# Attention logits of two heads issued as a pair of products with 64 contraction rows

## What was changed

`q_padded`, its clears and copies and its semaphore are gone. At each even i the program issues the logits of heads i and i+1 together. The products of the two heads take 64 rows each: head i the partitions 0 to 63 of `q_T` and `k_T`, head i+1 the partitions 64 to 127. They alternate, and write into different PSUM banks. An odd i issues no logits. PE waits for the maximum of head i-1 before the pair, where it waited for that of head i-2 before each head's logits. Nothing else of the loop changes on any engine.

```
@@ POOL
-            def clear_queries(i):
-                link(g.memset(QZ[i][:, :, :], 0.0))
-
-            def pad_queries(t):
-                wait(pool, s_logits, H * (t - 1))
-                for r in range(2):
-                    rs = slice(64 * r, 64 * r + 64)
-                    last = g.tensor_copy(QZ[t % 2][rs, :, :].rearrange("p (k r) n -> p k r n", r=2)[:, :, r, :],
-                                         QT[rs, :, 128 * t:128 * t + 128])
-                last.then_inc(s_queries_padded, 1)
-                pool.wait_ge(s_queries_padded, t + 1)
...
                 if p_ == 3:
                     g.memset(ZERO[:, :], 0.0).then_inc(s_zero, 1)
-                    clear_queries(0)
-                    pool.wait_ge(s_z_T_stored, NTURN)
-                    pad_queries(0)
-            pool.wait_ge(s_block_products, 3 * KB)
-            clear_queries(1)
-            for t in range(1, TP):
-                pad_queries(t)
             pool.wait_ge(s_smp_out_turned, BATCH_S)
@@ PE
             for i in range(TP * H + 3):
-                if i < TP * H:
+                if i < TP * H and i % 2 == 0:
                     t, h = divmod(i, H)
                     hp, n = h // 2, 128 * (t + 1)
-                    if h == 0:
-                        pe.wait_ge(s_queries_padded, t + 1)
-                    wait(pe, s_max_done, i - 1)
+                    wait(pe, s_max_done, i)
                     for k0 in range(0, n, 512):
                         m = min(512, n - k0)
-                        last = mm(PS[:, 2 * (i % 2) + k0 // 512, 0:m], QZ[t % 2][:, h, :], KT[:, hp, k0:k0 + m],
-                                  start=True, stop=True)
-                    last.then_inc(s_logits, 1)
+                        for r in range(2):
+                            rs = slice(HD * r, HD * r + HD)
+                            last = mm(PS[:, 2 * r + k0 // 512, 0:m], QT[rs, hp, 128 * t:128 * t + 128],
+                                      KT[rs, hp, k0:k0 + m], start=True, stop=True)
+                            if k0 + m == n:
+                                last.then_inc(s_logits, 1)
```

More of the change, by code:

```diff
@@ L176, in build @@
     OD = sb("attn_out_sample", [128, 2, 128], R6 + 18432 + 16384 + 7680)
-    QZ = [sb(f"q_padded_{i}", [128, H, 128], a) for i, a in enumerate((A0, R6 + 40960))]
     assert R6 + 18432 + 16384 + 8704 <= END
@@ L347, in build @@
     s_gate_a_loaded = [sem(f"gate_a_loaded_{i}") for i in range(2)]
-    s_queries_padded = sem("queries_padded")
     s_smp_out_turned = sem("smp_out_turned")
```

## What the kernel has to compute

```
score = sum_h w[t,h] * relu(q_idx[t,h] . k_idx[s])        # picks 256 keys for each query
logits = q . k_sel * HEAD_DIM ** -0.5                     # for each of 8 heads, HEAD_DIM = 64
logits = where(valid, logits, -inf)
p = softmax(logits)
out = p @ v_sel
```

## Baseline

| | |
|---|---|
| median of 3 runs | 1838.76 us |
| profiled execution, span from first to last instruction | 1838.4 us |
| PE busy | 1607.0 us (87%) |
| DVE busy | 825.6 us (45%) |
| ACT busy | 537.5 us (29%) |
| POOL busy | 441.6 us (24%) |

### Its profile

How to read it: one execution, slowest core, us unless ns; L and a number is a source line. 1 busy time by engine, 2 the same in 40 slices (tenths; PEclk the granted TensorE clock), 3 DMA queues, 4 the chain that set the end, 5 groups by cost and what they waited for, 6 DMA issues and landing times.

```text
span 1838.4 us, 24783 instructions
## 1 busy us (share of the span) xinstructions
PE 1607.0 (87%) x9886; PEld 1409.3 (77%) x9886; DVE 825.6 (45%) x1555; ACT 537.5 (29%) x1056; POOL 441.6 (24%) x482
## 2 busy tenths in 40 slices
PE   6988899999589988899999989999993499999920
PEld 5944699999567776799899889999993377777710
DVE  4048399999944443224455541114264011211117
ACT  4256222111155433204656530003111121111025
POOL 2700297422100000133343332332201200000045
PEclk8989999999899999999999999999997699999965
DMA  5100111222550007431111111116005687877645
GB/s 172 33 7 1 52 36 59 63 91 83 158 167 1 24 1 252 154 113 38 47 32 46 44 29 47 41 41 226 27 1 191 212 260 229 261 252 233 195 133 193
DMA packets 135785, 195.16 MB, mean 106 GB/s; under 512 B 14644, under 2 KB 88884, under 8 KB 135680
## 3 DMA queue, kind: packets, MB, share of 16 engines
q1 hardware_dynamic: 130496, 174.83, 30.2%
q0 software_dynamic: 5184, 18.88, 3.0%
HBM read 144.48 MB, written 49.20 MB: 105 GB/s over the span
## 4 chain that ended last, share of the span: by engine, by line
PE 66%; DVE 22%; DMA 3%; POOL 3%; ACT 3%; issue 2%; SPq 0%; POOLq 0%; DVEq 0%; ACTq 0%
PE psum L492 11%; PE psum L493 11%; PE psum L494 11%; PE psum L1209 9%; PE psum L1230 6%; DVE compare_out L1731 5%; DVE psum L1731 5%; PE psum L1066 4%; PE psum L1054 3%; PE psum L1028 2%; PE psum L1075 2%; PE psum L932 2%; DVE scores L1692 1%; PE psum L1201 1%; PE psum L1126 1%
## 5 line engine op out<-in xcount | busy, mean ns | idle before, releaser
L492 PE MATMUL psum<-x_hi,ring_hi 128*128 128x384 f32 x768 | 259.2, 337 | 0.5 <-ACT v L1366 0.5
L493 PE MATMUL psum<-x_hi,ring_lo 128*128 128x384 f32 x768 | 256.7, 334 | 0.0
L494 PE MATMUL psum<-x_lo,ring_hi 128*128 128x384 f32 x768 | 256.7, 334 | 0.0
L822 POOL CAST ring_hi<-ring_raw 128x512 fp32r<-128x512 f32 x88 | 65.0, 738 | 566.8 <-PE psum L494 394.8
L1209 PEld LDWEIGHTS psum<-expert_rows_T,w_gate_up 128*128 128x128 f32 x1024 | 169.1, 192 | 8.5 <-issue 8.5
L492 PE MATMUL psum<-w_hi,x_hi 128*128 128x256 f32 x576 | 169.3, 294 | 5.0 <-DVE channel_vectors L1637 3.7
L1209 PE MATMUL psum<-expert_rows_T,w_gate_up 128*128 128x192 f32 x1024 | 171.0, 329 | 0.7 <-ACT expert_rows_T L1562 0.7
L493 PE MATMUL psum<-w_hi,x_lo 128*128 128x256 f32 x576 | 164.7, 286 | 0.0
L494 PE MATMUL psum<-w_lo,x_hi 128*128 128x256 f32 x576 | 164.5, 286 | 0.0
L492 PEld LDWEIGHTS psum<-x_hi,ring_hi 128*128 128x128 f32 x768 | 144.2, 188 | 1.7 <-ACT v L1366 0.7
L493 PEld LDWEIGHTS psum<-x_hi,ring_lo 128*128 128x128 f32 x768 | 144.2, 188 | 1.1
(11 more groups left out here) (322 smaller groups left out, 3200.4 us busy)
## 6 DMA issues: line engine op xcount, KB each, us to landing
w_gate_up<-in_w_gate_up SPq DMA_DIRECT2D x16, 2048.0 KB, 8.9
ring_raw<-in_w_in SPq DMA_DIRECT2D x64, 256.0 KB, 3.0
w_down<-in_w_down SPq DMA_DIRECT2D x16, 1024.0 KB, 6.3
x_by_expert<-zeros SPq DMA_DIRECT2D x32, 384.0 KB, 5.2
expert_rows<-x_by_expert SPq DMA_DIRECT2D x16, 768.0 KB, 11.0
y_by_expert<-expert_out SPq DMA_DIRECT2D x16, 768.0 KB, 7.4
w_raw<-in_w_in SPq DMA_DIRECT2D x16, 512.0 KB, 4.5
k_cache<-in_cache_k SPq DMA_DIRECT2D x8, 1024.0 KB, 8.1
```

Source lines behind the costliest of these rows:

```text
L492: nc.tensor.matmul(out, ah, bh, start=first, stop=False)
L493: nc.tensor.matmul(out, al, bh, start=False, stop=False)
L494: return nc.tensor.matmul(out, ah, bl, start=False, stop=last)
L822: link(g.tensor_copy(RHI[:, p_ % 2, :, :], RRAW[:, p_ % 2, :, :]))
```

## Measured

New time over old: 1.0049, so close to no change.

The changed kernel takes 1847.58 us (median of 4 runs, 1846.92 to 1852.0), the kernel before 1839.64 us (4 runs, 1838.23 to 1840.95): ratio 1.0049 with the interval 1.0034 to 1.0063. It is slower by about 0.5%. The forecast was 1841.1 us, and "no change" had the larger chance (0.50, against 0.36 for slower). The measured time lies in the range given (1835 to 1858), but outside the forecast's own 1837 to 1845. It falls among the times of the rival of dearer shape changes or a low clock in tiles 0 and 1 (1845 to 1851).

What follows compares the result with a forecast made beforehand. It took PE to bound the loop's larger tiles, with ACT's copy exposed after the change. Pair cycles +3.0, once-a-tile work +0.3 and POOL -0.95 gave +2.35 us, so a 1841.1 us median, range 1835 to 1858.

Steps and rivals of the forecast that it cites:

- the rival of dearer shape changes or a low clock in tiles 0 and 1: Rival for the loop: 0.32 us per shape change, or longer low clock in tiles 0 and 1; 1845 to 1851 us, chance 0.14.
- Side by side: Logits on PE: a pair of heads costs one head's 1.72 us in tile 7, 31 us less PE work in all.
- The exposed copy: Before an even head's values PE waits for ACT's copy; in tile 7, 1.35 of 1.72 us saved come back.
- PE's sum: Rival for the loop: no exposed copy, cycle 7.30 us in tile 7; 1821 us, chance 0.07.
- The change of shape: Each pair on PE pays for switching to 64 rows and back: 0.13 us in and 0.15 us out.
- The row of 32 columns: Sample attention's return from 32 columns to 128, used as nearest evidence: 0.15 us for one change of array shape.
- The term for the turned output: In tiles 4 to 7 PE's turned output falls into the new gap before values: 0.43 us each, -1.7 in all.
- once a tile: Turned output on PE and DVE's low part, done once per tile, together add 0.3 us.
- DVE's low part: Low part and odd head's copy must fit beside one pair's logits, delaying the next maximum: 2.0 us over seven tiles.
- Tiles 0 and 1: Loop's first tiles, priced like tile 3 at +0.15 us per pair, called the least certain.
- POOL: Removing fills and copies beside DVE's bit search before the loop gains 0.95 us, bounds 0 and 2.2.
- The sum: Whole kernel: +3.0 + 0.3 - 0.95 = +2.35 us on the profiled execution, median 1841.1 us.

Runs made afterwards that it cites:

- pair_128: The changed kernel with 128 rows in every logits product, so the two heads of a pair can't run side by side: 1856.47 us, ratio 1.0094 to before.
- after_both: The changed kernel with transposes ahead of the previous head's values on PE and the copy ahead of the exponential on ACT: 1809.62 us, ratio 0.9837 to before.
- after_swap: The changed kernel with only PE's order changed, transposes of head i-2 ahead of values of head i-3: 1842.92 us, ratio 1.0024 to before.
- single_64: The kernel before without POOL's clears and copies, one head a step, each head's logits on its own 64 rows: 1867.68 us, ratio 1.0146.
- pair_128_to_tile_1: The changed kernel with 128-row logits products in tiles 0 and 1 only, 64-row pairs from tile 2 on: 1842.71 us, ratio 1.0016 to before.
- no_padding: The kernel before without POOL's clears and copies, logits reading all 128 rows of q_T and k_T: 1840.0 us, ratio 1.001.
- before_both: The kernel before with transposes ahead of the previous head's values on PE and the copy ahead of the exponential on ACT: 1822.62 us, ratio 0.9913.

## Review

### Why the prediction was right or wrong

**Side by side: right.** Both heads' first passes start together, the pair takes 1.92 us against 3.43 in pair_128, and that is worth 16.3 us in tiles 2 to 7.

**The exposed copy: right in kind, a little too small for the steady cycle.** The forecast change of a pair's cycle was -0.12, +0.10 and +0.17 us in tiles 7, 5 and 3. Measured from the starts of logits, as means over a tile's cycles, it is 8.60 to 8.51, 6.60 to 6.72, 4.80 to 4.97, so -0.09, +0.12 and +0.17. But these means hold the cycle with the turned output, which the forecast priced apart. The last full cycle of each tile, which has none, went from 8.75 to 8.81, 6.67 to 6.90 and 4.88 to 5.06: +0.06, +0.23 and +0.18. So that the means fit so closely is partly luck. That the copy is the reason was shown by after_both: with the copy ahead of the exponential and the transposes ahead of the values the cycle fell to 7.38. PE's swap alone (after_swap) left the wait. The Trainium skill, "TensorEngine Tiling (Array Packing)", PSUM Bottleneck, says that tiling doesn't speed up the copies out of PSUM, which may become the bottleneck; the trace agrees for the old order (23.1 us of waits), while in after_both a copy of the same 1.02 us holds nobody up in tile 7, so here its place decided and not its speed. The rival "PE's sum" (7.30 in tile 7) described what the code could have done in another order, not this one.

**The change of shape: mis-sized.** I had taken 0.13 in and 0.15 out. Into a pair it is 0.20: a pair's 1.92 against 1.72. Out of it 0.19 to 0.20: values 1.98 behind a pair against 1.78; single_64 gives 0.39 for both. The row of 32 columns was the right kind of row: it is a change into transposes, and there the 0.15 held (after_both); for the way in and for values it was 0.05 too cheap, and the 0.13 that I took for the way in was 0.07 too cheap. The Trainium skill, "TensorEngine Tiling (Array Packing)", Key Properties, says that a change of tiling mode drains the array; the trace agrees in so far as each change costs time, 0.15 to 0.20 us. That it is a drain isn't shown. Of the 0.12 too little per pair, only the 0.07 in front is on the path in most tiles; over 24 pairs that is 1.7 us. Tiles 2 to 7 came out at +2.4 where the forecast's cycles give +1.8 (4 x (-0.12 + 0 + 0.10 + 0.14 + 0.17 + 0.15)), so part of it was made good elsewhere. The term for the turned output names some of that. It was to fall into the new gap in tiles 4 to 7 and give 0.43 each. In tile 7 the cycle that holds it went from 8.97 to 8.59 us and the next from 8.75 to 8.81, a difference of 0.44; in tile 6 it is about 0.4, in tile 5 0.1 to 0.2, in tile 4 nothing. So that half of "once a tile" was right in the two largest tiles; the +2.0 for DVE's low part I didn't separate.

**Tiles 0 and 1: the step that failed.** "Tiles 2, 1 and 0 are taken like tile 3 at +0.15, though they are the least certain": for tiles 0 and 1 that is +1.2 us, and it was +4.7 in the profile. The step was to take the price of a middle tile, which runs at full clock, for two tiles at the loop's start. pair_128 (4.9 less in tiles 0 and 1, same order) and pair_128_to_tile_1 (4.3 less) show that this comes with the 64 rows, and the windows show the clock at 0.50 for longer in just this stretch. Tile 2, at full clock, loses 0.6 us; if each of the two lost as much without the clock, some 3.4 us of the 4.7 are the clock's (an estimate, no run separates them). The rival named the clock, and gave it and the shape change together 0.14. Its times came from a change of shape at 0.32, which measured 0.15 to 0.20, with nothing for the clock; and 1841.1 plus its 6 to 10 us is 1847 to 1851, the 1845 is not worked out. That 1847.58 falls there is mostly luck. The earlier trace rows had the hint in one number, 0.97 over the whole loop. Windows of 10 us at its start would have shown a stretch at half clock ahead of the tiles that I took at full clock.

**POOL: a real stall, but no gain that can be told.** The two slow steps of DVE in the earlier trace rows were read rightly, and they repeat. All three profiled kernels with the padding have the long step beside POOL's fill (0.82 us each), here before_both, and the changed kernel takes 0.17 there, as forecast:

```profile
397.11 0.82 DVE L1741 TENSOR_SCALAR kept_bits<-counts 128x7 int32<-128x7 f32 x1
399.29 0.17 DVE L1720 TENSOR_SCALAR kept_bits<-counts 128x7 int32<-128x7 f32 x1
```

The time didn't follow: no_padding has a ratio of 1.001 (0.9996 to 1.0023), where -0.95 us would be 0.9995. The loop's start varied by 7.6 us between two profiles whose kernels have nearly the same median, and a term of this size disappears in that.

**The sum.** In the loop +7.1, of which 4.7 in tiles 0 and 1 and 2.4 behind them; POOL nothing; the sample attention +1.5: about +8.6 us, and the medians differ by 7.9. These terms are from one profile of each kernel, so that they nearly meet the medians proves little. Without the samples and with the forecast's +1.2 for tiles 0 and 1 the time would have been some 1843 (an estimate). So "no change" turned into "slower" mainly by tiles 0 and 1, that is by the 64 rows there (pair_128_to_tile_1), and in them, by the estimate above, mostly by the clock.

**Open.** The sample attention took 77.5 to 80.2 us in the eleven profiles (before 78.2, after 79.7, pair_128 77.5, before_both 80.2). It doesn't follow the change, and I didn't separate it. The +0.3 for work done once a tile had no run of its own.

### What to carry to other kernels

When an instruction gets faster or moves, look for what it had covered: the stretch where it is missing anyway, here the drain of the loop, shows the wait that will appear. Before packing an array, see whether a copy out of PSUM can stand ahead of the long operation that it queues behind, and the transposes ahead of the work that doesn't feed them: here pairing cost 7.1 us of loop in the old order and gained 10.9 in the new one, and the order alone was worth 16.5 us of the median. Small tiles at the start of a stage need their own windows, with the clock, and shouldn't be given the price of a middle tile.

### What the runs showed that I had not expected

- With 64-row products in the first tiles the granted clock stays at 0.50 longer: until 525 us in pairs, until 550 us for single heads (21.3 and 22.2 us for tiles 1 and 2, before 12.8 and 16.1). With 128 rows in the same order it is 1.00 from 515 us on. Counted from the loop's start the low clock lasts 47 us in single_64 against 10 in no_padding, 23 in the changed kernel against 8 in pair_128, and 13 in after_both against 6 in before_both (which also differs in pairing), each from one profile. 64-row products that begin in tile 2 keep it at 1.00. Why the two cases differ is open.
- PE busy for 16.27 of 19 us at a clock of 0.98, with its last long product ending 1.4 us ahead of the loop, doesn't carry the full clock into the loop: from 504 us on it is 0.50.
- Two products of 64 rows start 6 ns apart and a pair of 512 columns takes what one takes, 0.43 us a pass, beside 0.20 us into the shape and 0.15 (to transposes) to 0.20 (to values) out of it.
